# A hybrid decoder layer on eight cores: recurrent steps queued one block later, and the first convolution tap on ACT

**Trace summary.** How to read it: one execution, slowest core, us unless ns; L and a number is a source line. 1 busy time by engine, 2 the same in 40 slices (tenths; PEclk the granted TensorE clock), 3 DMA queues, 4 the chain that set the end, 5 groups by cost and what they waited for, 6 DMA issues and landing times.

```text
span 2000.2 us, 28025 instructions; the slowest of 8 cores (1983.3 to 2000.2 us)
## 1 busy us (share of the span) xinstructions
PE 1584.9 (79%) x8281; PEld 749.9 (37%) x8430; DVE 1352.0 (68%) x2553; ACT 763.8 (38%) x1270; POOL 140.3 (7%) x121
## 2 busy tenths in 40 slices
PE   0542431666899998899899889988998999897895
PEld 0110111344344454444344434443453444443442
DVE  0688686466577488848865885688488748865544
ACT  0476564244254235315431642244135315431310
POOL 2121112000001000100010010001000200010000
PEclk9876665675899999999999999999999999998898
DMA  9799878025424423451544254335414551542353
GB/s 183 105 120 122 110 98 163 9 84 164 126 89 163 128 49 125 170 156 37 169 148 106 69 188 133 69 99 190 136 46 141 175 130 45 186 129 76 106 163 111
DMA packets 96939, 240.80 MB, mean 120 GB/s; under 512 B 16436, under 2 KB 34740, under 8 KB 96056
## 3 DMA queue, kind: packets, MB, share of 16 engines
q1 hardware_dynamic: 69160, 197.34, 30.9%
q0 software_dynamic: 27632, 41.67, 16.3%
HBM read 263.26 MB, written 36.71 MB: 150 GB/s over the span
## 4 chain that ended last, share of the span: by engine, by line
PE 50%; DVE 24%; issue 14%; DMA 5%; ACT 5%; DVEq 1%; another core or an unknown queue 0%; POOL 0%; ACTq 0%; SPq 0%; POOLq 0%
PE ps L585 15%; PE ps L564 9%; PE ps L571 8%; DVE lt L950 5%; PE ps L603 5%; PE ps L333 4%; DMA w_in_sb<-w_in 2%; DVE lt L996 2%; DVE bnst L1122 2%; DVE hs_sb L950 2%; PE ps L373 2%; DMA xh<-xpreT 2%; DVE hidT L950 2%; DVE xh L950 2%; PE ps L502 2%
## 5 line engine op out<-in xcount | busy, mean ns | idle before, releaser
L564 PE MATMUL ps<-h1T,wgu 128*128 128x512 bf16 (+1 forms) x1544 | 356.0, 374 | 30.2 <-DVE hs_sb L950 21.6
L571 PE MATMUL ps<-h1T,wgu 128*128 128x512 bf16 (+1 forms) x1553 | 348.4, 366 | 1.6
L585 PE MATMUL ps<-wdn,hidT 128*128 128x512 bf16 (+1 forms) x1415 | 326.6, 383 | 12.3 <-DMA wdn<-wdn_b 5.6
L564 PEld LDWEIGHTS ps<-h1T,wgu 128*128 128x128 bf16 x1584 | 146.0, 104 | 204.0 <-issue 72.4
L571 PEld LDWEIGHTS ps<-h1T,wgu 128*128 128x128 bf16 x1584 | 150.0, 102 | 173.7 <-issue 13.4
L585 PEld LDWEIGHTS ps<-wdn,hidT 128*128 128x128 bf16 (+1 forms) x1452 | 137.7, 99 | 174.5 <-issue 25.1
L821 ACT ACTIVATE hs_sb<-ps 128x512 f32<-128x512 f32 (+1 forms) x198 | 108.6, 550 | 189.7 <-PE ps L564 179.2
L950 DVE SCALAR_TENSOR_TENSOR xh<-xh,st,vrow_sb 128x1024 f32<-128x1024 f32 (+1 forms) x132 | 168.7, 1283 | 7.9 <-DVE st L1151 0.9
L950 DVE SCALAR_TENSOR_TENSOR hs_sb<-hs_sb,ps 128x512 f32<-128x512 f32 (+1 forms) x198 | 124.8, 630 | 71.1 <-ACT hs_sb L821 71.0
L333 PE MATMUL ps<-xh,w_in_sb 128*128 128x512 bf16 x250 | 81.3, 486 | 109.7 <-DMA w_in_sb<-w_in 60.2
L950 DVE SCALAR_TENSOR_TENSOR xh<-xh,ps 128x512 f32<-128x512 f32 (+1 forms) x66 | 41.0, 681 | 171.9 <-PE ps L585 171.5
(11 more groups left out here) (189 smaller groups left out, 2081.0 us busy)
## 6 DMA issues: line engine op xcount, KB each, us to landing
wgu<-wgu_b SPq DMA_DIRECT2D x198, 512.0 KB, 3.6
wdn<-wdn_b SPq DMA_DIRECT2D x198, 256.0 KB, 2.9
xh<-xmain SPq DMA_DIRECT2D x32, 512.0 KB, 5.3
yp<-xh SPq DMA_DIRECT2D x32, 512.0 KB, 5.8
wgu_b<-w_gu POOLq DMA_DIRECT2D x6, 1536.0 KB, 31.4
xh<-xpreT POOLq DMA_DIRECT2D x8, 1024.0 KB, 26.3
hidT<-xmainT POOLq DMA_DIRECT2D x8, 1024.0 KB, 11.7
wdn_b<-w_dn POOLq DMA_DIRECT2D x6, 768.0 KB, 36.8
```

Of the source, the lines that this page charges most:

```text
L564: m = pe.matmul(bG[:, 0:ncol], wgu[:, sl, 0, k, :], h1T[:, k, 0:ncol], start=k == 0, stop=k == 7)
L571: m = pe.matmul(bU[:, 0:ncol], wgu[:, sl, 1, k, :], h1T[:, k, 0:ncol], start=k == 0, stop=k == 7)
L585: m = pe.matmul(ps[s][0:nt, :], hidT[:, f, s * nt:(s + 1) * nt], wdn[:, i % 4, f2, :], start=f == 0, stop=f == NF - 1)
```

**Starting point.**

| what | value |
| --- | --- |
| median of 3 runs | 2007.34 us (2006.13 to 2011.71) |
| the profiled execution's own time | 2001.82 us |
| its span, slowest core | 2000.2 us |
| PE busy | 1584.9 us (79%) |
| DVE (vector engine) busy | 1352.0 us (68%) |
| ACT busy | 763.8 us (38%) |
| POOL busy | 140.3 us (7%) |
| `hs_sb<-hs_sb,ps` on DVE | x198, 630 ns each |
| `hidT<-hs_sb,ps` on DVE | x198, 636 ns each |
| from 700 to 1950 us: PE L359 (sums of squares) waited for ACT `lt` L740 | 29.9 us, 15 times |
| the same stretch: PE L564 (gate) waited for DVE `hs_sb` | 18.2 us, 34 times |
| the same stretch: PE L347 (recurrence gates) waited for ACT `xcb` L713 | 12.5 us, 13 times |

**Computes.**

```python
z = einsum('bsd,de->bse', x, w_in) + b_in
xr, gate, q, k, v = split(z, SPLITS)
xc = conv_b; for j in range(4): xc = xc + x_ext[:, j:j + s] * conv_w[j]
r = sigmoid(xc @ w_a + b_a); i = sigmoid(xc @ w_x + b_x)      # block-diagonal
log_a = -8 * r * softplus(-lru_lambda); a = exp(log_a)
u = sqrt(-expm1(2 * log_a)) * (i * xc)
h_t = a_t * h_{t-1} + u_t
y_lru = gelu(gate) * h
y_attn = swa_banded(rope(q), rope(k), v, sinks)                # window 128
mixed = concat(rms_norm(y_lru), rms_norm(y_attn))
h1 = layer_norm(ALPHA * x + mixed @ w_out + b_out)
hid = silu(h1 @ w_gate) * (h1 @ w_up)
h2 = layer_norm(ALPHA * h1 + hid @ w_down)
```

**Modification.** The tables move most steps of the recurrence, the second norm and the attention by one block; the attention ends one step later, inside the down projection. In the main tiles, the first tap of the convolution, `x0 = xe * w0 + b`, is an ACT Identity with scale and bias instead of a vector operation. It waits for the copy `HX` that puts the three carried tokens in front, and the second tap waits for it.

```diff
-ATT_AT = 17
+ATT_AT = 18
 ATT_END = ATT_AT + 9
 CONV = (0, 1, 8, 9)
 CAST = (1, 2, 9, 10)
-GATE = (2, 3, 10, 11)
-NEG = (3, 4, 11, 12)
-ROOT = (5, 13)
-SCAN = (6, 7, 14, 15)
-MIXL = (7, 8, 15, 16)
-SQS = (8, 9, 16, 17)
-LN2_STAT = (2, 2, 3, 4)
-LN2_ROOT = 5
-LN2_MUL = (5, 5, 11, 12)
-LN2_ADD = (10, 10, 13, 13)
+GATE = (3, 4, 11, 12)
+NEG = (4, 5, 12, 13)
+ROOT = (6, 14)
+SCAN = (7, 8, 15, 16)
+MIXL = (8, 9, 16, 17)
+SQS = (10, 11, 17, 18)
+LN2_STAT = (2, 2, 3, 3)
+LN2_ROOT = 6
+LN2_MUL = (6, 6, 11, 11)
+LN2_ADD = (10, 10, 13, 14)
 # ACT
+        def first_tap(T, c):
+            sl = slot_of(T, c)
+            ac.wait_ge(*l_v[T, c, "HX"])
+            if c >= 2:
+                ac.wait_ge(*l_v[T, c - 2, "U2"])
+            ac.activation(sl.x0, sl.xe[:, 0:512], AF.Identity, scale=fm(C_CONVW + c), bias=fm(C_CONVB + c)).then_inc(
+                *l_a.tick(T, c, "C0"))
...
                 if k == CAST[c]:
                     xc_cast(n, c)
+                if k == CONV[c]:
+                    first_tap(n, c)
 # vector engine, conv(T, c)
-            ve.tensor_scalar(sl.x0, sl.xe[:, 0:ncol], cw(0), fm(C_CONVB + c), ALU.mult, ALU.add).then_inc(*l_v.tick(T, c, "C0"))
+            if T <= SMP:
+                ve.tensor_scalar(sl.x0, sl.xe[:, 0:ncol], cw(0), fm(C_CONVB + c), ALU.mult, ALU.add).then_inc(*l_v.tick(T, c, "C0"))
             for j in (1, 2):
-                ve.wait_ge(*l_v[T, c, "C%d" % (j - 1)])
+                if j == 2 or T <= SMP:
+                    ve.wait_ge(*l_v[T, c, "C%d" % (j - 1)])
+                else:
+                    ve.wait_ge(*l_a[T, c, "C0"])
                 stt(sl.x0, sl.xe[:, j * tsz:j * tsz + ncol], cw(j), sl.x0, ALU.mult, ALU.add).then_inc(*l_v.tick(T, c, "C%d" % j))
```

**Outcome.** Slower: a run takes 1.1% more time than it did.

The changed kernel takes 2030.62 us (median of 4 runs) beside 2006.74 us before, a ratio of 1.0108 with a 95% interval of 1.0082 to 1.0134: slower by some 22 us. The profiled execution took 2025.35 us. Some executions of every kernel here are slower, with a lower granted clock on one die, so the ratios go by the other executions alone while the medians are over all.

A forecast was written before the change was run, and what follows sets the result against it. The prediction took the vector engine to set the pace beside gate/up. Its terms, -2.1 + 0.9 + 2.6 = +1.4 us a tile over seven full tiles, gave about +10 us: 2017 us, range 1998 to 2029.

The forecast's parts named there:

- Beside gate/up the vector engine sets the pace: Gate/up: the vector engine has no idle stretch above 0.5 us; TensorE waits for it about 9 us a tile.
- The last scan stands a block later: Gate/up: one more TensorE block (4.45 us) before the last scan, less 1.5 and 0.8 us, ends it about 2.1 us earlier.
- the attention slot that leaves gate/up: Attention slot moved from gate/up into the down projection: gives back 0.9 us of the gain, a +0.9 us term.
- The tap was charged 0.8 us a tile: Convolution beside gate/up: copy and second tap go from 1.06 to about 1.3 us apart, 0.2 us lost four times a tile.
- No work is saved by the tap on ACT: Convolution's first tap: it leaves the vector engine, but a 0.72 us ACT operation and two hand-overs mean no work saved.
- TensorE waits 2.6 us before down block 11: Down projection: some 0.7 us of slack meet 3.3 us of delay from the later attention, so TensorE waits 2.6 us.
- The down term as a whole: Down projection: 0.9 us for the attention slot and 2.6 us for TensorE's wait.
- Seven full tiles alike: Whole kernel: the sum of +1.4 us a tile applied to seven full tiles, about +10 us.
- The way to the other side: Down projection: slack is larger and absorbs the later attention; 1.2 us a tile won, 1999 us; faster was given 0.24.

**Why the prediction was right in its direction and short in its size.**

The main cause of the slowdown is the attention's move by one step. Moved alone in the kernel before, it costs 1.41% (2035.91 us); the rest of the change without it costs nothing (ratio 1.0000, 0.9986 to 1.0015). It acts through a queue: the last attention product ends 4.4 us later, counted from the first down product (17.3 us against 12.9 us), so the square root and the four scalings come later, and the evacuations queued behind them on the vector engine free the accumulators too late for down block 11. With those evacuations queued ahead of the scalings, the changed kernel took 2004.18 us, ratio 0.9994, with its attention still one step later than before. The down projection of a full tile tells the same: 41.4 us before, 46.3 us after, 41.5 us with the attention put back, 43.3 us with the evacuations first.

Point by point, as the prediction put it:

- Beside gate/up the vector engine sets the pace, and TensorE waits for it 60.6 us between 700 and 1950 us: misread in part. Only 18.2 us of these end on the vector engine; 29.9 and 12.5 us end on ACT. ACT waits for the vector engine in turn (7.65 us in the one row read), so that the rest is the vector engine's too was argued and not read.
- The last scan stands a block later, so gate/up ends 2.1 us earlier, 0.9 us of it the attention slot that leaves gate/up: right in sign, small in size. The six full tiles from the second on gained 3.4 us each. With the attention moved alone they gained 2.0 us, and with all the rest and the attention put back 1.6 us (104.1 to 102.5 us), where 0.9 and 1.2 us were said. Why the attention's share is more than its slot was not tried.
- The tap was charged 0.8 us a tile: copy and second tap moved from 1.06 to 1.17 us apart, 0.4 us for four, and putting the tap back changed nothing (1.0110 against 1.0108).
- No work is saved by the tap on ACT: borne out. The vector engine is busy 17 us less by this (32 operations of 0.54 us), and it waits for ACT instead (0.67 us for a tap).
- TensorE waits 2.6 us before down block 11: right. In the tile read it waited 0.34 and 2.20 us, 2.5 us.
- The down term as a whole, 0.9 us for the attention slot and 2.6 us for the wait, 3.5 us together, was mis-sized: it measured 4.9 us. Two things were left out. One is the granted clock behind the wait. In the tile read it fell to half in the 3.4 us after it, the lower of the two levels (1.2 GHz). It fell so in 32 of the 56 down projections (seven full tiles, eight cores), and in none before the change; those 32 took 46.8 us, the other 24 took 45.6 us. A fall thus cost 1.2 us, 0.7 us a tile on average. The other is that the accumulators come free one after the other: the four evacuations take 2.47 us, the products of block 11 start in pairs 0.6 us apart, and in a tile where the clock stayed at 1.00 its eight products took 2.39 us instead of 1.89 us, 0.5 us more.
- Seven full tiles alike, +1.4 us each: this step failed most. Six tiles came out at 4.9 - 3.4 = +1.5 us, but by luck: gate/up won 1.3 us more than said and down lost 1.4 us more. The first full tile lost 3.2 us in gate/up and 5.4 us in down. It carries only the small sample tile's second norm, so before the change the vector engine was busy in 77 of the 96 us of that stage, against 89 of 104 us in the six (means over the cores), and there was less to win. The new order itself costs there: with the attention put back, that stage grew from 96.4 to 101.5 us. Step 8 now holds a scan and a convolution, 7.5 us on the vector engine from 1362.73 to 1370.25 in the later tile read, and behind it TensorE waits 3.0 us or more in each of the seven full tiles; before, no such wait was longer than 1.0 us in the six, and the first had none. The six win this back in other blocks, the first does not. That step 8 is the reason is argued from the trace; no run took it apart. The sample tile, left out of the sum, lost 1.9 us.

The sum said about +10 us; the ratio gives +22 us, at the upper edge of the range, which ended at 2029 us. The way to the other side, that the down projection would absorb the later attention, did not happen. That needed the evacuations ahead of the scalings, and brought the time back to that of before, not below it.

The granted clock, in windows of the changed kernel's tile (window, length, busy time and count of PE, PEld, DVE, ACT and POOL, granted clock, share of DMA, GB/s):

```profile
1447.80:1450.30 2.50, 0.33 (x4) 0.15 (x4) 2.50 (x5) 0.59 (x1) 0.00 (x0) 0.99 0.40 107
1450.30:1453.70 3.40, 3.37 (x9) 1.14 (x10) 1.68 (x3) 0.00 (x0) 0.00 (x0) 0.51 0.02 5
1453.70:1471.70 18.00, 18.00 (x94) 8.41 (x93) 1.03 (x2) 1.76 (x3) 0.91 (x1) 1.00 0.53 119
```

TensorE did no more than four transposes in the 2.5 us before the clock fell. The same four transposes and the same wait stand in the tile before it on this core, where the clock did not fall:

```profile
1264.02 2.39 PE L585 MATMUL ps<-wdn,hidT 128*128 128x512 bf16 x8 [2.20 <-DVE xh L961]
```

```profile
1264.00:1266.47 2.47, 2.43 (x13) 0.82 (x13) 1.67 (x3) 0.00 (x0) 0.00 (x0) 1.00 0.00 0
```

What decides between the two is not shown. The Trainium skill, page "TensorE: Matmul & The Clock Gate", section "Wait — 56ns, not 53.3ns?", gives 426.7 ns from start to start of a matmul of 512 columns when cold and 215.7 ns when warm. The trace agrees: eight of them, seven steps and the length of the last, took 3.51 us here, and 1.89 us at full clock.

**What to carry to other kernels.**

Before a step is queued later, look for the next thing queued behind it on the same engine, and for who waits for that: here the price was set by evacuations that had nothing to do with the attention but the queue. Where such a step must come late, put the releases of accumulators ahead of it. And count tiles at the ends of a pipeline on their own: the first full tile, with less work beside it, lost 3.2 us in gate/up by a change that won 3.4 us in each of the other six.

**What the runs showed of the hardware.**

Behind a wait of 2.2 us in an otherwise busy stretch of TensorE the granted clock fell to half for 3.4 us in 32 of 56 down projections, which cost 1.2 us each; in the other 24 it did not fall. With a wait of 0.35 us at the same place (0.7 us in the last of the seven), in the kernel with the evacuations first, it stayed at 1.00 in all 56.

Vector operations of 0.69 us took 1.7 to 2.1 us in the tile read beside GpSimd's additions to `xh`. GpSimd's timeline after, in the same tile (start, us, idle before and what ended it):

```profile
1394.47 3.29 POOL L1389 TENSOR_TENSOR xh<-xh,vrow_sb 128x1024 f32<-128x1024 f32 x1 [113.83 <-DMA xh<-xmain]
1398.47 2.35 POOL L1389 TENSOR_TENSOR xh<-xh,vrow_sb 128x1024 f32<-128x1024 f32 x1 [0.71 <-DMA xh<-xmain]
```

The vector engine's product at 1396.18 took 2.13 us and its next `lt` operation at 1399.68 took 1.68 us, each of them beside one of these, and each ended 0.55 us after the addition did (1397.76 and 1400.82). All 87 such operations over 1.5 us in the changed kernel, on all cores, ended 0.55 us after the addition that they started beside. The product at 1399.08, which reads one input from an accumulator (`ps`), took its 0.69 us beside the same addition. The Trainium skill, page "SBUF — State Buffer", section "SBUF: two separate sides", says that a vector operation with two inputs from SBUF and a GpSimd operation that reads SBUF hold a shared port in turn, each for its whole length. The trace agrees with the two lengths and ends; no run here took GpSimd's additions away. In gate/up of the six tiles the scans' operations were lengthened by 1.5 us a tile before the change and by 2.4 us after it, in the first full tile by 2.8 and by 4.5 us. So this did not bring the gain of the six, and it may be a part of the first tile's loss.
